# Experts' weights loaded as one 16 KB run on each partition instead of two of 8 KB

## The diff under test

Each partition gets eight neighbouring rows of gate and up (rows 8p to 8p+7) and four of down, so each 2 MB matrix lands as 128 runs of 16 KB instead of 256 of 8 KB. So that the transposed tokens meet the right rows, the features of a token are stored in another order ahead of the experts: by fours, alternately into the first and the second of its two rows. ScalarE does this as it copies the eight (layer 1: four) turned tiles out of PSUM, now with a destination in runs of four elements. Hidden features are split in pairs between the two halves of the PSUM partitions, so the moving operand of the gate and up matmuls is no longer 256 contiguous columns but 128 pairs of columns, with a step of four. The matmuls' number, sizes and order are as before, and so are the bytes loaded.

```diff
+        def scalar_turn_halved(act, book, g0):
+            b = book.base("turned", 8 - g0) - g0
+            book.base("turned_out", 4 - g0 // 2)
+            for g in range(g0, 8):
+                act.wait_ge(sig("turned"), b + g + 1)
+                dst = rowsY[:, g // 2, :].rearrange("p (x f c) -> p f x c", x=2, c=4)[:, 64 * (g % 2):64 * (g % 2) + 64, :, :]
+                act.activation(dst, ps[g % 4][:, :].rearrange("p (f x c) -> p f x c", x=2, c=4), ACT.Copy)\
+                   .then_inc(sig("odd_turned_out" if g % 2 else "even_turned_out"), 1)
...
         def rows_of_expert(ap):
-            return ap.rearrange("o (q p c) n -> p (o q) (c n)", q=2, p=P)
-
-        def halves(ap):
-            return ap.rearrange("p (q m) -> p q m", q=2)
+            return ap.rearrange("o (p c) n -> p (o c n)", p=P)
+
+        def hidden_half(w, k, q):
+            return w[:, 512 * k:512 * k + 512].rearrange("p (m x c) -> p m x c", x=2, c=2)[:, :, q, :]
...
-                    sp.dma_start(halves(third_at(buf, j)), rows_of_expert(src)).then_inc(lk(f"{name}_loaded", L), 16)
+                    sp.dma_start(third_at(buf, j), rows_of_expert(src)).then_inc(lk(f"{name}_loaded", L), 16)
...
                             for q in range(2):
                                 last = pe.matmul(ps[2 + j][BLK * q:BLK * q + BLK, 0:256], x,
-                                                 third(h, j)[:, 512 * k + 256 * q:512 * k + 256 * q + 256],
+                                                 hidden_half(third(h, j), k, q),
                                                  start=(k == 0), stop=(k == KT - 1))
...
-                scalar_turn(act, book, rows_dst(rowsY), 2 * (t0 // P), alone=True)
+                scalar_turn_halved(act, book, 2 * (t0 // P))
```

More of the change, by code:

```diff
@@ L380, in tensor_turn, with scalar_turn @@
                 last.then_inc(sig("turned"), 1)
-        def scalar_turn(act, book, dst, g0=0, alone=False):
+        def scalar_turn_halved(act, book, g0):
[6 more added lines that the diff above has]
+                   .then_inc(sig("odd_turned_out" if g % 2 else "even_turned_out"), 1)
+        def scalar_turn(act, book, dst, g0=0):
             b, h = book.base("turned", 8 - g0) - g0, book.base("turned_out", 4 - g0 // 2) - g0 // 2
-            for g in range(g0, 8, 1 if alone else 2):
+            for g in range(g0, 8, 2):
                 act.wait_ge(sig("turned"), b + g + 1)
@@ L1826, in sync_experts_ahead @@
                         sp.wait_ge(lk(f"{name}_loaded", L), 16)
-                    sp.dma_start(halves(third(x, j)), rows_of_expert(a["moe_" + name][L][x:x + 1, :, :]))\
+                    sp.dma_start(third(x, j), rows_of_expert(a["moe_" + name][L][x:x + 1, :, :]))\
                       .then_inc(lk(f"{name}_loaded", L), 16)
```

## The computation

```python
D_MODEL, EXPERT_HIDDEN, MOE_EXPERTS, MOE_TOP_K = 1024, 512, 32, 2
xb = h[buf_tok].reshape(n_blocks, MOE_BLOCK, d)
def expert_block(args):
    xblk, e = args
    return (jax.nn.silu(xblk @ w_gate[e]) * (xblk @ w_up[e])) @ w_down[e]
yb = lax.map(expert_block, (xb, blk_exp)).reshape(-1, d)
y_s = yb[dest] * gate_s[:, None].astype(h.dtype)
return jnp.zeros_like(h).at[tok_s].add(y_s)
```

## Baseline

| what | value |
|---|---|
| time of the profiled execution | 2945.44 us |
| its span | 2943.6 us |
| PE busy | 2546.3 us (87%) |
| DMA moved | 561.04 MB, mean 191 GB/s |
| experts' weights | 59 loads each of gate, up and down, 2048 KB |
| issue to landing of one such load | 15.1 us (median) |
| 1200 to 1400 us (experts, layer 0) | 419 GB/s, PE busy 84.87 and 76.07 us of 100 |
| 1400 to 1500 us | 395 GB/s, PE busy 87.55 us |
| 1500 to 1600 us | 356 GB/s, PE busy 90.32 us |
| 2500 to 2800 us (experts, layer 1) | 420, 416 and 413 GB/s, PE busy 82.18, 76.56 and 75.66 us of 100 |

### Profiler output for the unedited kernel

The page is one execution under the profiler, slowest core; times in us unless marked ns, Lnnn a source line. Parts: engine busy times, 40 slices in busy tenths (PEclk is TensorE's granted clock), DMA queues, the critical chain, the costliest instruction groups (busy, mean ns, idle before and its releaser), DMA issues. The chain is left out here.

```text
span 2943.6 us, 33357 instructions
## 1 busy us (share of the span) xinstructions
PE 2546.3 (87%) x12301; PEld 1503.2 (51%) x12302; DVE 656.6 (22%) x1566; ACT 591.7 (20%) x1232; POOL 219.9 (7%) x363
## 2 busy tenths in 40 slices
PE   7988989899999996977898959888999997877775
PEld 3554455554444444544544536646668884444443
DVE  1333251551010013000000033433341112000002
ACT  3232200552000002111111122320351011111111
POOL 5000000000000000111121200000000001111111
PEclk9988999999999997999999979899999997999997
DMA  7201102113555432999989532211213466999991
GB/s 255 72 29 50 43 1 71 22 37 125 197 193 193 171 143 118 397 419 420 403 344 391 215 113 75 64 49 38 58 44 115 150 246 254 419 418 414 411 398 49
DMA packets 186392, 561.04 MB, mean 191 GB/s; under 512 B 24058, under 2 KB 129080, under 8 KB 133824
## 3 DMA queue, kind: packets, MB, share of 16 engines
q1 hardware_dynamic: 170816, 536.04, 47.6%
q0 software_dynamic: 14656, 20.68, 2.1%
q10 hardware_dynamic: 832, 3.15, 0.3%
HBM read 562.40 MB, written 22.02 MB: 199 GB/s over the span
## 5 line engine op out<-in xcount | busy, mean ns | idle before, releaser
L1869 PE MATMUL banks<-arena,Y 128*64 128x256 f32 x4352 | 498.7, 385 | 103.0 <-DMA arena<-in_moe_w_gate_dram 55.4
L1869 PEld LDWEIGHTS banks<-arena,Y 128*64 128x64 f32 x4352 | 326.7, 139 | 297.6 <-issue 106.9
L564 PE MATMUL banks<-hT,arena 128*128 128x512 f32 (+1 forms) x1216 | 448.4, 525 | 26.1 <-ACTq L358 12.9
L564 PEld LDWEIGHTS banks<-hT,arena 128*128 128x128 f32 x1216 | 233.9, 194 | 226.9 <-issue 202.1
L1459 PE MATMUL banks<-hT,arena 128*128 128x512 f32 (+1 forms) x1024 | 337.0, 487 | 0.4 <-ACTq L358 0.4
L1459 PEld LDWEIGHTS banks<-hT,arena 128*128 128x128 f32 x1024 | 193.2, 190 | 140.9 <-issue 127.7
L1884 PE MATMUL banks<-arena,scr 128*64 128x512 f32 x1088 | 256.0, 613 | 6.1 <-ACT scr L1903 5.8
L1459 PE MATMUL banks<-Y,arena 128*128 128x512 f32 (+1 forms) x512 | 170.3, 486 | 0.0
L1884 PEld LDWEIGHTS banks<-arena,scr 128*64 128x64 f32 x1088 | 79.3, 140 | 135.7 <-issue 118.6
L1914 DVE TENSOR_TENSOR scr<-scr,banks 128x256 f32<-128x256 f32 x68 | 28.6, 421 | 530.8 <-PE banks L1869 530.8
L1459 PEld LDWEIGHTS banks<-Y,arena 128*128 128x128 f32 x512 | 97.3, 190 | 67.8 <-issue 61.2
(11 more groups left out here) (350 smaller groups left out, 2418.3 us busy)
## 6 DMA issues: line engine op xcount, KB each, us to landing
arena<-in_moe_w_gate_dram SPq DMA_DIRECT2D x59, 2048.0 KB, 15.1
arena<-in_moe_w_up_dram SPq DMA_DIRECT2D x59, 2048.0 KB, 15.2
arena<-in_moe_w_down_dram SPq DMA_DIRECT2D x59, 2048.0 KB, 15.1
arena<-in_w_in_dram SPq DMA_DIRECT2D x76, 1024.0 KB, 5.2
arena<-in_w_ada_dram SPq DMA_DIRECT2D x48, 1024.0 KB, 6.3
arena<-in_w_branch_dram SPq DMA_DIRECT2D x32, 512.0 KB, 3.4
arena<-in_w_out_dram SPq DMA_DIRECT2D x8, 1024.0 KB, 4.9
arena<-moe_outputs POOLq DMA_DIRECT2D x6, 1024.0 KB, 7.1
```

Source lines behind the costliest of these rows:

```text
L564: last = pe.matmul(bank[:, t["t0"]:], w, hT[:, k, t["t0"]:], start=(k == 0), stop=(k == KT - 1))
L1869: last = pe.matmul(ps[2 + j][BLK * q:BLK * q + BLK, 0:256], x, third(h, j)[:, 512 * k + 256 * q:512 * k + 256 * q + 256], start=(k == 0), ...
```

## On the chip

Change in run time: +2.1%.

The kernel took 3010.33 us in the median of 4 runs (3004.8 to 3014.84), against 2947.11 us before (now the median of 4 runs, one more than the 3 with 2949.99): the ratio is 1.0214, with a 95% interval of 1.0187 to 1.024.

The account below looks back on a forecast made before the run. DMA bandwidth was taken to bound the kernel where the change acts, about 650 us of load-bound experts' blocks. Taking 10 us off 2950 gave about 2940 us, with a range of 2915 to 3020.

Parts of the forecast that it names:

- A gain of 10 us: Load-bound stretches of both layers' experts, about 650 us: larger packets take off 1.5%, 10 us, at most 3%, 20 us.
- DMA bandwidth bounds the kernel: Layer 1's experts and first 280 us or so of layer 0's: about 650 us at the loads' pace, 416 to 419 GB/s.
- The rest of layer 0's experts: Layer 0's experts after the first 280 us or so: bound by TensorE, expected not to move.
- The slower case: GpSimd's queue: doubled packets lengthen indirect DMA waits, about 20 us a block, near 3150 us; slower by over 0.3%: chance 0.30.
- The other suspicion: GpSimd's indirect DMAs: the wait is for one 2 MB transfer, about 5 us whatever its packets, so nothing changes; no chance given.
- The moving operand in pairs: Gate and up matmuls: 256 columns in pairs, 32 matmuls expected to stay at 3.67 us.
- a dearer matmul: Gate and up: even 1 us more each would mostly vanish in layer 1's load waits, not in layer 0's late blocks.
- The reordered copies of ScalarE: ScalarE's copies of turned tiles out of PSUM: 12 in all, costing under 2 us.

## Afterwards

### Why the prediction was wrong

**The forecast and the main cause.** A gain of 10 us, to 2940 us, was forecast as the likeliest case, and the kernel became 63 us slower (3010.33 for 2947.11 us). The main cause is that GpSimd's chain became the bound of the experts' stage. Per block GpSimd issues a gather (the rows of a later block) and a scatter (the output of an earlier one), and after each it copies the next index column and drains, and stands still until about the time when the indirect DMA has landed. Weight packets of 16 KB lengthened a standstill from 6.3 to 7.4 us in the mean, and the chain of a block from 15.0 to 17.2 us, above the 15.6 us at which the loads had paced the blocks. Where TensorE had waited for loads, a block now took 17.0 us instead of 15.6 to 15.7, and TensorE waited 129.2 us for gathered rows instead of 12.5. Two runs show it from both sides: with the weights again in 8 KB packets and everything else as changed, the kernel took 2948.04 us, as before the change (2943.71 us on that chip); with the 16 KB packets kept, but both index columns copied together with one drain, ahead of the gather and the scatter, it took 2924.4 us.

**"DMA bandwidth bounds the kernel" was right before the change and wrong after it.** The profile before did show that GpSimd's two indirect DMAs came to about 15 us of a block's 15.6. This near-tie was seen, but only as the way in which the forecast could fail, with a chance of 0.30, and the sum was made as if the loads would stay the bound: it put the longer waits of GpSimd at nothing. That is the step that failed. A chain at 96% of the period, whose waits are in the same DMA engines that the change touches, should have carried the likeliest case.

**"The rest of layer 0's experts is bound by TensorE and shouldn't move" missed too.** The last 20 of its 38 blocks took 280.8 us instead of 263.4, half of that layer's loss. They weren't bound by TensorE alone before either: with the copies and the drain put together in the kernel before, they took 248.4 us.

**That 3010 us lies inside the range of 2915 to 3020 us is luck.** Neither of the cases that were worked out leads there: the gain gave 2940 us, and the way to the slower side gave 3150 us, outside the range.

**The slower case was sized too high.** Its time was given as 3150 us, with blocks of 20 us, on the estimate that the part of a standstill that the weights add, 5.4 us, doubles with the packets. With one drain per block in both versions, an indirect DMA landed in 8.2 to 8.3 us beside packets of 16 KB and in 6.7 to 6.9 us beside 8 KB. With no loads in flight it landed in 2.2 us, as the DMA view of the kernel before from 2882 to 2900 us shows:

```profile
Y<-moe_rows,gi POOLq DMA_INDIRECT x2, 2.2
moe_outputs<-Y,si POOLq DMA_INDIRECT x1, 2.2
```

So the part that the weights add grew from about 4.6 to about 6.05 us, by a third. If it is made of a fixed part and one in proportion to the packets' length, the fixed one is the larger (an estimate from these two points). The Trainium skill, "DMA: Bandwidth & Descriptors", in "Queues, rings and completion order", says that each DMA engine goes round the queues that have work and changes between them only at the end of a packet. What the Trainium skill calls a packet there can hold several descriptors and needn't be what the profile counts as one; if it grows with the runs of 8 and 16 KB, small transfers wait longer by that rule. These runs agree in direction (6.7 to 8.2 us), and show less than proportion.

**The other suspicion, that a standstill is as long as one 2 MB load whatever its packets, fell.** With loads of 1 MB in 8 KB packets it was 6.2 us, about as with loads of 2 MB in 8 KB packets, and with loads of 2 MB in 16 KB packets 7.4 us.

**The gain that was forecast exists where it was looked for, once GpSimd is out of the way.** For larger packets 10 us were taken off. With one drain per block in both versions, the blocks that wait for loads took 537.2 us with 16 KB packets and 547.6 us with 8 KB, 10.4 us less. But the whole kernel gained only 4.4 us (2924.4 for 2928.82 us, hardly clear of the runs' scatter), since in the other blocks, mostly paced by TensorE and its dearer matmuls, 6.1 us went back (one trace of each version).

**The moving operand in pairs was expected at an unchanged 3.67 us for 32 matmuls, and took 3.84 us,** 5% more. It was also judged that even a dearer matmul would mostly vanish in the waits for the loads. With 8 KB packets and the pairs, the kernel was indeed within 0.2% of the kernel before (ratio 1.0009, up to 1.002). Where nothing else held TensorE up, it didn't vanish: a block took 12.4 us instead of 12.1. The reordered copies of ScalarE, put at under 2 us, cost nothing that the traces show: 605 ns each, as the copies before them (604 ns). The Trainium skill, "SBUF — State Buffer", in "Door 1: The DMA port swizzle", says that consecutive accesses to the same 16-byte line run at full bandwidth, with two per line as the least, and that each access that crosses to a new line pays a penalty. Pairs of float32 are just at that least, and the traces show them 5% below the contiguous rate; no run here separates the crossing from other causes.

### What to carry to other kernels

When a profile shows a bound, list every chain that runs once per period with its own length beside the period; one that nearly fills it (here 15.0 of 15.6 us) is the next bound, and a change that touches anything it waits in has to be costed there first. Larger packets on a bulk queue were paid for here by the small DMAs that share its engines: 2% on the blocks that wait for loads was bought with about 1.5 us on every gather and scatter. Where an engine stands still behind its own DMA because it drains for a small copy, make the copies together ahead of both DMAs: here that alone was worth 0.5% in the kernel before and turned the change from 2% slower to 0.7% faster.

### What the runs showed of the hardware that wasn't expected

- GpSimd's copy right behind an indirect DMA runs at once (0.2 us), but after the drain that follows it the next indirect DMA starts only at about the landing of the one before: 6.2 us idle with a landing of 6.6 to 6.8 us, and 0.85 us with empty queues. With no copy and drain between a gather and the scatter after it, the scatter was held only by VectorE (2.68 us) while the gather took 8.2 us to land.
- Beside weights in packets of 8 and 16 KB at full load, an indirect DMA lands in 6.7 to 6.9 and 8.2 to 8.3 us. In the traces one such packet occupies a DMA engine for 0.31 and 0.61 us, so the 1.45 us more are, by an estimate from these figures, about five packets' lengthening. What makes up the part that doesn't grow stays open.
- The moving operand as pairs of float32 with a step of four costs 5% (3.84 for 3.67 us).
- Waits for rows of 5.0, 3.0 and 2.0 us were followed by 16 down matmuls in 5.38, 5.35 and 5.13 us (in the kernel after, in the one with contiguous columns and in the kernel before), and one of 1.3 us by 16 in 3.65 us.
